# Twelve gate columns carried beside the values' weights, in a two-block layer kernel on one core

**Profile.** The page is one execution under the profiler, slowest core; times in us unless marked ns, Lnnn a source line. Parts: engine busy times, 40 slices in busy tenths (PEclk is TensorE's granted clock), DMA queues, the critical chain, the costliest instruction groups (busy, mean ns, idle before and its releaser), DMA issues.

```text
span 1968.0 us, 32526 instructions
## 1 busy us (share of the span) xinstructions
PE 1921.3 (98%) x13840; PEld 1726.2 (88%) x13840; DVE 1265.3 (64%) x1771; ACT 1106.0 (56%) x1506; POOL 69.8 (4%) x66
## 2 busy tenths in 40 slices
PE   6999999999999999999899999999999999999998
PEld 6999989999888888888899999888889999888887
DVE  5878865655444444654698987654558888865453
ACT  5877755544443333434656588825564657874451
POOL 0111100000000000000000101100000000010000
PEclk9999999999999999999999999999999999999999
DMA  6544464444455555565544443313655443332153
GB/s 221 193 171 175 169 219 172 150 150 150 171 192 194 193 193 195 190 251 193 206 162 159 162 147 133 129 66 114 222 198 212 162 162 141 127 141 87 66 208 134
DMA packets 52272, 328.61 MB, mean 167 GB/s; under 512 B 7968, under 2 KB 10144, under 8 KB 14368
## 3 DMA queue, kind: packets, MB, share of 16 engines
q1 hardware_dynamic: 52128, 326.54, 45.9%
HBM read 320.23 MB, written 6.29 MB: 166 GB/s over the span
## 4 chain that ended last, share of the span: by engine, by line
PE 81%; DVE 8%; ACT 5%; DMA 4%; issue 2%; SPq 0%; DVEq 0%; ACTq 0%
PE z L321 36%; PE z L309 31%; DMA w_raw<-in_w_dram 3%; DVE w_lo L280 2%; ACT w_hi L273 2%; PE aux L2732 2%; PE aux L1112 1%; DVE conv L2200 1%; PE z L345 1%; DVE acc L2043 1%; PE z L333 1%; PE aux L1160 1%; PE aux L2630 1%; PE aux L1177 1%; PE aux L2737 1%
## 5 line engine op out<-in xcount | busy, mean ns | idle before, releaser
L280 DVE TENSOR_TENSOR w_lo<-w_raw,w_hi 128x2048 fp32r<-128x2048 f32 x274 | 631.5, 2306 | 427.0 <-ACT w_hi L273 426.6
L273 ACT ACTIVATE w_hi<-w_raw 128x2048 fp32r<-128x2048 f32 x286 | 547.8, 1917 | 490.7 <-PE z L321 237.7
L309 PE MATMUL z<-xn_hi,w_hi 128*128 128x256 f32 x2112 | 624.2, 296 | 2.6 <-DVE xn_lo L235 1.3
L309 PE MATMUL z<-xn_lo,w_hi 128*128 128x256 f32 x2112 | 598.4, 283 | 0.0
L309 PE MATMUL z<-xn_hi,w_lo 128*128 128x256 f32 x2112 | 598.2, 283 | 0.0
L309 PEld LDWEIGHTS z<-xn_hi,w_hi 128*128 128x128 f32 x2112 | 405.6, 192 | 21.5 <-issue 13.0
L309 PEld LDWEIGHTS z<-xn_lo,w_hi 128*128 128x128 f32 x2112 | 406.1, 192 | 5.0 <-issue 4.3
L309 PEld LDWEIGHTS z<-xn_hi,w_lo 128*128 128x128 f32 x2112 | 405.6, 192 | 0.0
L321 PE MATMUL z<-w_hi,xn_hi 128*128 128x512 f32 x568 | 223.0, 393 | 0.0
L321 PE MATMUL z<-w_hi,xn_lo 128*128 128x512 f32 x568 | 221.1, 389 | 0.0
L321 PE MATMUL z<-w_lo,xn_hi 128*128 128x512 f32 x568 | 221.0, 389 | 0.0
(11 more groups left out here) (428 smaller groups left out, 2528.5 us busy)
## 6 DMA issues: line engine op xcount, KB each, us to landing
w_raw<-in_w_dram SPq DMA_DIRECT2D x287, 1024.0 KB, 4.8
gate_w<-in_lru_w_dram SPq DMA_DIRECT2D x8, 512.0 KB, 6.3
x_t<-state_dram SPq DMA_DIRECT2D x2, 2048.0 KB, 7.8
x_first<-in_x_dram SPq DMA_DIRECT2D x4, 512.0 KB, 6.7
x_t<-in_x_dram SPq DMA_DIRECT2D x1, 2048.0 KB, 10.7
state_dram<-x_t SPq DMA_DIRECT2D x2, 1024.0 KB, 5.2
pw<-in_pw_dram SPq DMA_DIRECT2D x2, 1024.0 KB, 6.4
state_dram<-x_t SPq DMA_DIRECT2D x8, 256.0 KB, 2.2
```

The costliest lines, as they stand in the source:

```text
L273: act.activation(self.k.w_hi[:, n % SLOTS], self.k.w_raw[:, raw], ACT.Copy).then_inc(self.s.rounded, 1)
L280: dve.tensor_tensor(self.k.w_lo[:, n % SLOTS], self.k.w_raw[:, (m + self.odd) % RAW], self.k.w_hi[:, n % SLOTS].bitcast(F32), ALU.subtract ...
L309: ins = pe.matmul(out, w[:, kk], x[:, kk], start=kk == 0 and j == 0, stop=kk == KT - 1 and j == 2)
```

**Old kernel.**

- median of three runs: 1971.19 us
- profiled execution: 1969.74 us
- its span, first to last instruction: 1968.0 us
- TensorE matmul busy: 1921.3 us, 98%
- TensorE weight loads busy: 1726.2 us, 88%
- VectorE busy: 1265.3 us, 64%
- ScalarE busy: 1106.0 us, 56%
- mean rate of memory traffic: 167 GB/s

**Reference program.**

```python
p = rms_norm_2(x, norm_w[l]) @ w_in[l]
qa, ka, va, za, ub, zb, qkv_c, b_c, a_c, zc = _split_cols(p)   # b_c and a_c: 6 columns each
oa = sliding_window_sink_attention(qa, ka, va, sinks[l]) * jax.nn.silu(za)
...
beta = jax.nn.sigmoid(b_raw)
g = -jnp.exp(a_log) * jax.nn.softplus(a_raw + dt_bias)
gc = jnp.cumsum(g within chunks of 64 tokens)
...
x = x + concatenate([oa, ob, oc]) @ w_out[l]
```

**Change tried.** The twelve gate columns are set behind the 256 value columns, so that a row of weights has 268 columns (in steps of 272). A slot of 2048 columns then holds 7 rows in place of 8; slots 10 and 11 carry 14 of the 16 rows, and the last two come as `v_rest` (128 x 544) by the transfer that brought the narrow weights. ScalarE rounds `v_rest` between the rounding of slot 13 and `key_in(1)`; VectorE makes its residual behind the residual of slot 13; TensorE runs 42 matmuls for slot 10, 42 for slot 11 and 12 for `v_rest`, all with 268 columns, into z0 and z1. The gates come out with tokens on partitions. ScalarE copies them to `z12` in six small pieces in front of its copies of the values. `narrow`, `turn_narrow`, their copies, rounding and residual are gone. The gate steps are 27 for 28 and stay at their place in VectorE's list; `cumulated` stays after slot 23; `beta` is one operation for two. The row constants get a semaphore of their own. The core of the diff:

```diff
-SOFTPLUS_STEPS, RCHAIN_1, GATE_STEPS = 26, 3, 28
+V_COLS, V_STEP, V_ROWS = 268, 272, 7
+SOFTPLUS_STEPS, RCHAIN_1, GATE_STEPS = 26, 3, 27
...
-    def halves(self, pe, n, half, outs, x_hi, x_lo):
+    def values_and_gates(self, pe, n, part, outs, x_hi, x_lo):
...
-        for kk in range(8):
-            row = 8 * half + kk
+        for kk in range(V_ROWS):
+            row = V_ROWS * part + kk
             for m in range(2):
                 t = slice(P * m, P * m + P)
                 for j, (x, w) in enumerate(((x_hi, w_hi), (x_hi, w_lo), (x_lo, w_hi))):
-                    ins = pe.matmul(outs[m], x[:, row, t], w[:, kk], start=row == 0 and j == 0, stop=row == KT - 1 and j == 2)
+                    ins = pe.matmul(outs[m], x[:, row, t], w[:, kk, 0:V_COLS], start=row == 0 and j == 0, stop=False)
...
-                sp.dma_start(w12[:].rearrange("p k n -> p (k n)"), k.w12[layer]).then_inc(s.narrow_in, 16)
+                sp.dma_start(v_rest[:].rearrange("p k n -> p (k n)"), k.v_rest[layer]).then_inc(s.narrow_in, 16)
...
         ring.round(act, SLOT_KV + 5)
+        act.wait_ge(s.narrow_in, since.narrow_in + 16)
+        act.activation(v_rest_hi[:], v_rest[:], ACT.Copy).then_inc(s.rounded12, 1)
         key_in(1)
...
-        act.wait_ge(s.used, since.used + SLOT_KV + 4)
+        act.wait_ge(s.bg, since.bg + 1)
         for b in range(2):
+            act.activation(z12[:, b, 0::2], z[b][:, T:V_COLS:2], ACT.Copy).then_inc(s.zcopied, 1)
+            for hf in range(2):
+                act.activation(z12[part_of(1 - hf), b, 1::2], z[b][part_of(hf), T + 1:V_COLS:2], ACT.Copy).then_inc(s.zcopied, 1)
             act.activation(values[:, b], tile(b), ACT.Copy).then_inc(s.emptied, 1)
...
         for n in range(SLOT_KV + 1, SLOT_KV + 4):
             ring.residual(dve, n + 3)
+            if n == SLOT_KV + 2:
+                dve.wait_ge(s.rounded12, since.rounded12 + 1)
+                dve.tensor_tensor(v_rest_lo[:], v_rest[:], v_rest_hi[:].bitcast(F32), ALU.subtract).then_inc(s.split12, 1)
             taps(4)
...
-        dve.wait_ge(s.zturned, since.zturned + 1)
-        for o in range(2):
...
-            glink(lambda: dve.tensor_tensor(g_x[:, :, o::2], raw, bias, ALU.add))
+        dve.wait_ge(s.zcopied, since.zcopied + 6)
+        glink(lambda: dve.tensor_tensor(g_x[:], z12[:, :, H:2 * H], rows[:, 1:2].to_broadcast([P, 2, H]), ALU.add))
...
-        ring.halves(pe, SLOT_KV + 3, 1, (tile(0), tile(1)), k.xn_hi, k.xn_lo)
+        ring.values_and_gates(pe, SLOT_KV + 3, 1, with_gates, k.xn_hi, k.xn_lo)
+        pe.wait_ge(s.split12, since.split12 + 1)
+        for kk in range(KT - 2 * V_ROWS):
...
+                    ins = pe.matmul(with_gates[m], x[:, row, t], w[:, kk, 0:V_COLS], start=False, stop=row == KT - 1 and j == 2)
+        ins.then_inc(s.bg, 1)
...
-            if n == 20:
-                narrow()
-            if n == 21:
-                turn_narrow()
             if n == 23:
                 cumulated()
```

More of the change, by code:

```diff
@@ L1295 @@
     "ylo "
-    "rounded12 split12 bg zcopied zturned negexp gexped gchain sums scalars scexps "
+    "rounded12 split12 bg zcopied rows_in negexp gexped gchain sums scalars scexps "
     "copied conv silued squared summed std norm "
@@ L1415, in layer_parts @@
     turn = put("turn", [P, P])
-    w12 = put("w12", [P, KT, 2 * H])
-    w12_hi, w12_lo = (put(n, [P, KT, 2 * H], F32R) for n in ("w12_hi", "w12_lo"))
-    z12 = put("z12", [P, 2, T])
+    v_rest = put("v_rest", [P, KT - 2 * V_ROWS, V_STEP])
+    v_rest_hi, v_rest_lo = (put(n, [P, KT - 2 * V_ROWS, V_STEP], F32R) for n in ("v_rest_hi", "v_rest_lo"))
+    z12 = put("z12", [P, 2, 2 * H])
     rows = put("rows", [P, 2, H])
@@ L2533, in tensor @@
         pe.wait_ge(s.opened, since.opened + 4)
-        ring.halves(pe, SLOT_KV + 2, 0, (tile(0), tile(1)), k.xn_hi, k.xn_lo)
+        with_gates = tuple(z[b][:, 0:V_COLS] for b in range(2))
+        ring.values_and_gates(pe, SLOT_KV + 2, 0, with_gates, k.xn_hi, k.xn_lo)
         pe.wait_ge(s.turn_in, since.turn_in + 16)
@@ L2539, in tensor @@
         pe.matmul(aux[3][:, 0:2 * T], k.blocks[:], q_sq[:], start=True, stop=True).then_inc(s.kturned, 1)
-        ring.halves(pe, SLOT_KV + 3, 1, (tile(0), tile(1)), k.xn_hi, k.xn_lo)
+        ring.values_and_gates(pe, SLOT_KV + 3, 1, with_gates, k.xn_hi, k.xn_lo)
+        pe.wait_ge(s.split12, since.split12 + 1)
+        for kk in range(KT - 2 * V_ROWS):
+            row = 2 * V_ROWS + kk
+            for m in range(2):
+                t = slice(P * m, P * m + P)
+                for j, (x, w) in enumerate(((k.xn_hi, v_rest_hi), (k.xn_hi, v_rest_lo), (k.xn_lo, v_rest_hi))):
+                    ins = pe.matmul(with_gates[m], x[:, row, t], w[:, kk, 0:V_COLS], start=False, stop=row == KT - 1 and j == 2)
+        ins.then_inc(s.bg, 1)
         def turn_queries(i):
@@ L2553, in turn_queries @@
             pe.matmul(aux[at + 1][:, 0:2 * T], k.blocks[:], q_sq[:], start=True, stop=True).then_inc(s.qturned, 1)
[L2555 to L2558, removed]
-                    ins = pe.matmul(z[3][0:2 * H, 0:T], w[:, kk], x[:, kk], start=kk == 0 and i == 0,
-                                    stop=kk == KT - 1 and i == 2)
-            ins.then_inc(s.bg, 1)
-        def turn_narrow():
-            pe.wait_ge(s.zcopied, since.zcopied + 3)
-            for o in range(2):
-                for b in range(2):
-                    at = 32 * o + 16 * b
-                    ins = pe.transpose(z[3][:, at:at + 2 * H], z12[0:2 * H, o, P * b:P * b + P], k.ident[0:2 * H, 0:2 * H])
-            ins.then_inc(s.zturned, 1)
         def cumulated():
             pe.wait_ge(s.cumulate_in, since.cumulate_in + 48)
-            pe.wait_ge(s.gexped, since.gexped + 3)
+            pe.wait_ge(s.gexped, since.gexped + 2)
             pe.wait_ge(s.gchain, since.gchain + GATE_STEPS)
@@ L3026, in build, with value_slots @@
         whole(k, t)
-def half_slots(matrix, start):
-    chunk = matrix[:, start:start + 2 * P].reshape(2, 8, P, 2 * P).transpose(0, 2, 1, 3)
-    return chunk.reshape(2, P, SLOT_COLS)
+def value_slots(matrix, values, gates):
+    rows = np.zeros((KT, P, V_STEP), np.float32)
+    rows[:, :, 0:T] = matrix[:, values:values + T].reshape(KT, P, T)
+    rows[:, :, T:V_COLS] = matrix[:, gates:gates + V_COLS - T].reshape(KT, P, V_COLS - T)
+    rows = rows.transpose(1, 0, 2)
+    slots = np.zeros((2, P, SLOT_COLS), np.float32)
+    for part in range(2):
+        slots[part, :, 0:V_ROWS * V_STEP] = rows[:, V_ROWS * part:V_ROWS * part + V_ROWS].reshape(P, V_ROWS * V_STEP)
+    return slots, rows[:, 2 * V_ROWS:].reshape(P, (KT - 2 * V_ROWS) * V_STEP)
 def feature_slots(matrix, column_tiles):
@@ L3088, in lay_out @@
     out_order = [4 * c + w for c, w in OUT_ORDER]
-    w_2 = [np.concatenate([feature_slots(w, conv + tiles(k_, 2)), half_slots(w, v_),
+    with_gates = [value_slots(w, v_, b_) for w in w_in_2]
+    w_2 = [np.concatenate([feature_slots(w, conv + tiles(k_, 2)), slots,
                            feature_slots(w, tiles(q_, 6) + tiles(za, 6) + heads + tiles(zb, 4) + tiles(zc, 6)),
-                           token_slots(out, wide(0))[out_order]], 0) for w, out in zip(w_in_2, w_out_2)]
+                           token_slots(out, wide(0))[out_order]], 0) for (slots, _), w, out in zip(with_gates, w_in_2, w_out_2)]
     a["w"] = np.concatenate([w_1] + w_2, 0)
-    a["w12"] = w_in_2[:, :, b_:b_ + 12].reshape(LAYERS, KT, P, 12).transpose(0, 2, 1, 3).reshape(LAYERS, P, KT * 12)
+    a["v_rest"] = np.stack([rest for _, rest in with_gates], 0)
     rows = []
```

45 lines of the change are left out of this document (15 added, 30 removed).

**Estimate beforehand.** TensorE was busy 98% of the span, with VectorE only 2.9 us behind at the running sums. Removing 5.91 us a layer would net 1.9 us in all, 1.1 with one clock fall: 1971.19 to 1970.0 us, range 1966.5 to 1973.8.

**Outcome.** The edit hardly moved the run time (+0.18%).

The changed kernel takes 1974.19 us (median of 20 runs, 1970.78 to 1980.57), the kernel before, in 20 runs beside them, 1969.36 (1967.33 to 1973.84). The ratio is **1.0018** (95% interval 1.0012 to 1.0024), some 3.5 us slower (the two medians lie 4.8 apart). The profiled execution, 1970.87 us with a span of 1969.1, lies at the fast end of its runs; it shows where the time went, and less than the typical loss.

The account below looks back on a forecast made before the run.

Parts of the forecast that it names:

- the load of slot 11: On SP's queue behind the transfer grown from 98 to 278 KB; its delay was taken as 0.1 us.
- S: TensorE's lateness on reaching slot 15: 0.66 + 0.99 + 0.10 = 1.75 us in layer 0, 0.43 + 0.99 + 0.10 = 1.52 in layer 1.
- Rival 3: The larger transfer holds up slot 11's load, 2.6 us a layer if all felt; 1972.6 middle, 1975.2 end; chance 0.12.
- they give nothing back: Six matmuls leaving slot 10 stood ahead of the key's turning product, which waits for ScalarE, so no time is regained.
- The 0.99 us behind the key's product: On TensorE before slot 12, 42 and 12 matmuls (6.75 us) replace 48 (5.76 us): 0.99 us more.
- The rounding in front: ScalarE rounds v_rest before the second key's copies, making TensorE 0.66 us late in layer 0 and 0.43 in layer 1.
- Where the gain stops: From slot 15 VectorE hangs on ScalarE's root and runs S late; the gain is 2.6 - S, 1.9 us for both layers.
- The wait at the sums: At the running sums TensorE waits some 2.4 us for VectorE's decay_rate.
- The clock: After the new wait TensorE's clock may halve for 3 us, losing 1.5; one fall in two layers taken, gain 1.1 us.
- theory B: Follow-up theory, not in the prediction: the half-speed clock behind TensorE's new wait is the cost; that wait absorbs the late load.
- Rival 1: TensorE stays the pace because the gate steps are ready in time; 8.5 us gained, 1962.7 us; chance 0.10.
- Rival 4: Matmuls of 268 columns cost a step, at worst as 512: 9.8 us a layer, 1989.5 us; chance 0.04.

Follow-up runs that it names:

- e2: The changed kernel with ScalarE's rounding of v_rest moved ahead of the rounding of slot 13; ratio 1.0013 to the kernel before.
- e3: The changed kernel with TensorE's running sums moved from behind slot 23 to behind slot 24; ratio 1.0016 to the kernel before.
- e5: The changed kernel with ScalarE's weight roundings ahead of the query's roots at slots 15, 17 and 19; ratio 0.9962 to the kernel before.
- e15: The changed kernel with only the row constants' transfer moved behind the load of slot 12; ratio 0.9992 to the kernel before.
- e1: The changed kernel with the transfers of v_rest and the row constants moved behind the load of slot 12; ratio 0.9992 to the kernel before.
- e8: The kernel before with its own narrow transfer and row constants moved behind the load of slot 12; ratio 0.9985 to the kernel before.
- e6: The kernel before with ScalarE's weight roundings ahead of the query's roots at slots 15, 17 and 19; ratio 0.9998 to the kernel before.
- e7: The changed kernel with v_rest and row constants behind slot 12's load and roundings ahead of roots at slots 15, 17, 19; 1957.66 us, ratio 0.9930.
- e9: The changed kernel with the moves of e7 and v_rest's rounding ahead of that of slot 13; ratio 0.9933 to the kernel before.
- e11: The kernel before with its narrow transfer padded to rows of 368 columns (1472 bytes); one execution, slot 11 landing after 6.41 and 6.30 us.
- e12: The kernel before with its narrow transfer padded to rows of 512 columns (2048 bytes); one execution, slot 11 landing after 6.66 and 7.55 us.
- e4: The kernel before with its narrow transfer padded to v_rest's length, 2176 bytes a row in place of 768; ratio 1.0034 to the kernel before.
- e14: The changed kernel with only v_rest's transfer moved behind the load of slot 12, row constants left ahead of slot 11; ratio 0.9994.

**Why the prediction was wrong.**

**The step that failed is the load of slot 11.** The prediction bounded the delay of its landing by 0 and by issue and bytes growing in step, and took 0.1 us, "because the load behind it needs only its place in the queue". It measured 1.2 and 2.0 us in the profiled execution (0.5 and 2.2 against TensorE's restart), and the load landed after 6.8 to 7.5 us in three other executions with the same order (e2, e3, e5), in both layers. That makes S, TensorE's lateness at slot 15, 1.98 and 3.51 us (43.16 - 41.17 and 43.49 - 39.98) where 1.75 and 1.52 were summed, and layer 1 has nearly all of the excess. It is the prediction's own sign of being wrong: "the load of slot 11 landing over 0.6 us later".

**Rival 3 had the size and not the cause.** It priced up to 2.6 us a layer by a longer issue and by bytes, 1972.6 us in its middle and 1975.2 at its end. The issue did not grow (0.73 and 0.43 us against 1.05 and 0.43), and the bytes cost nothing that the time shows once the row constants are out of the way (e15). No row of the kernel before showed the pair at work. The prediction let the constants keep their place in the queue "at no cost"; that they stood between the grown transfer and the load was on SP's list to be read.

**The front's other terms.** With the load in time (e1 against e8) S is 1.50 us in layer 0, 1.65 by the prediction's other two terms, and 0.38 in layer 1, where 1.42 were summed. There TensorE waits for nothing at the key's product, so the six matmuls taken from slot 10 do come back; the step "they give nothing back" holds only where TensorE waits. The 0.99 us behind the key's product is 0.92 to 1.00 by the starts: 27.91 us to the queries' turn in both layers against 26.99 and 26.91. The rounding in front is 0.48 for 0.66 and 0.43 (e2).

**Where the gain stops: right.** The wait at the sums was forecast at 2.4 us and is 2.66 and 2.65; S, which was wrong, drops out of it. VectorE, held by the root, takes back the rest of the removed work: e5 frees it and 5.9 us a layer come out, e6 shows that in the kernel before nothing hung on it, e3 that covering the wait alone is no use.

**The clock: right in its price.** The prediction has the rest shorter by 2.6 us where the clock holds and by 1.8 where it falls. It fell in both layers after the wait, not in one, and for 3.4 us in place of 3: the rest is 1.58 and 1.77 us shorter. In layer 1 of e1 it held behind the wait, and the rest is 137.69, 2.52 us shorter. In layer 1 of e15 it stayed low twice as long, and 0.35 us is left:

```profile
1550.12:1689.98 139.86, 135.18 (x1060) 127.16 (x1059) 120.74 (x232) 96.71 (x149) 9.98 (x7) 0.98 0.42 150
1608.30:1615.00 6.70, 6.20 (x29) 6.23 (x30) 6.46 (x13) 4.78 (x10) 0.00 (x0) 0.50 0.40 148
```

So theory B has a true part: in layer 1 a fall of 3.4 us costs about 0.8 us (138.44 against 137.69) and one twice as long 2.2. It isn't where the kernel became slower: that was the front.

**The sum.** The two layers lose 1.98 + 3.51 at the front and win 1.58 + 1.77: 2.1 us slower, where 3.3 lost and 4.4 won were forecast. Of the 3.3 us between, 1.1 are the clock, and 2.2 are S. With the load in time S is 1.50 + 0.38 (e1 against e8), so the late load makes 3.6 of the 5.5 us, 3.4 more than the 0.2 counted for it; the front's other terms were over-priced by 1.2 (3.07 for 1.88). The rest of the program differs by -1.0 us between these two executions (1969.1 - 1968.0 = 1.1), in stretches that the change does not touch, which is why the 20 runs, and not this pair, give the verdict.

Rival 1 (TensorE stays the pace) needed VectorE out of the way and came true only in e5, e7 and e9. Rival 4 (a step in the matmul's width) is excluded by 0.124 us.

**What to carry to other kernels.**

What this case shows: when a small transfer grows, look at its neighbours in the queue: what is issued between it and the next large load, and in how small pieces. Work taken off the busiest engine is won only as far as the next engine is ahead; find what that engine hangs on (here one root ahead of a rounding on ScalarE) and turn that order round together with the change, since each of the two alone shows little: the turn alone 0.9998, the change alone 1.0018, both 0.9962, and 0.9930 with the load in time.

**What the runs showed of the hardware.**

The delay by a pair of transfers was not expected. With 6 KB in pieces of 48 bytes a partition between them, a load of 1 MB lands after 5.2, 6.4, 7.1 and 7.4 us (means of the two layers, in the kernel before, e11, e12 and e4) behind a transfer of 96, 184, 256 and 272 KB; without these pieces after 5.0 us behind the 272 KB (e15); without the 272 KB after 5.7 us behind the pieces (e14); and without either after 5.1 (e1). The same order varies by execution: 5.18 and 5.26 us in the kernel before, 6.06 and 5.57 in e6, where nothing differs up to there. The packets show where the time goes. These are the 1.88 us in which the pieces of 48 bytes start, in layer 1 of the kernel after (1506.84 to 1508.72), and a stretch as long behind the start of v_rest in e15, where they are out of the way (1505.98 to 1507.86):

```profile
DMA packets 235, 0.26 MB, mean 140 GB/s; under 512 B 158, under 2 KB 158, under 8 KB 220
...
DMA packets 179, 0.75 MB, mean 400 GB/s; under 512 B 16, under 2 KB 16, under 8 KB 113
```

The queue moves 140 GB/s in place of 400 while the pieces pass. Why they pass so slowly, and whether it takes their small size, their place behind the long transfer and not ahead of it, or only a third transfer at that place, no run here shows.

The Trainium skill (DMA: Bandwidth & Descriptors, Specifications) gives 512 bytes as the least for full rate. The pieces of 48 bytes are far below it, and the trace agrees as far as the queue moves 140 GB/s while they pass. Alone ahead of the load they delay it by some 0.5 us, no more than the kernel before varies; that they cost 1.2 to 2.3 us behind a long transfer is this case's own number.
